# Expert weights of a mixture-of-experts layer loaded three deep in 2 KB pieces, and mLSTM rows turned inside the gate units, in a two-layer hybrid encoder

## The edit

Every expert part is stored in HBM as eight tiles of 128 rows of 512 floats, so that a load moves 2 KB pieces; before it moved rows of 16 KB. The three parts of a lane have a semaphore each, and a lane no longer waits for its last load to land: a load waits only until its slot has been read. The words of the load list (source, part, slot-free count) are packed in one. PE waits for a part through three semaphores of each lane. The rows of an iteration land in `xin`; ScalarE copies them to `xe` and issues the next load at once. The turning of the mLSTM rows goes into the eight gate units of the first round, two transposes a unit (six in the first), and `c_out` with it; the phase boundary, the clearing of `merged` and its first round of additions go. The second half of the branch weights has another place, and `h_tok` is loaded back after the gate units.

```diff
@@ SyncE, experts
-                entries = sp.value_load(tab[0:1, T_NEED + NENT - 1:T_NEED + NENT], min_val=3, max_val=NENT)
-
-                def load_lane0(n):
-                    src = l * (3 * NE) + sp.value_load(tab[0:1, bass.ds(n + T_SRC, 1)], min_val=0, max_val=3 * NE - 1)
-                    part = sp.value_load(tab[0:1, bass.ds(n + T_PART, 1)], min_val=0, max_val=2)
-                    free = sp.value_load(tab[0:1, bass.ds(n + T_FREE, 1)], min_val=1, max_val=3 * MAXI + 5)
-                    landed = sp.snap(n * 16)
-                    sp.wait_ge(lane_in[0], landed)
-                    sp.wait_ge(e_pe, free)
-                    sp.dma_start(arena[:, bass.ds(part * SLOT, SLOT)],
-                                 a["w_moe"][bass.ds(src, 1)].rearrange("o p n -> (o p) n")).then_inc(lane_in[0], 16)
...
+                experts0 = sp.value_load(tab[0:1, T_COUNT:T_COUNT + 1], min_val=1, max_val=MAXI)
+                with sp.Fori(0, experts0) as n:
+                    for r in range(3):
+                        src, at, free = entry(sp, l, 0, n * 3 + (T_ENT + r))
+                        sp.wait_ge(e_pe, free)
+                        sp.dma_start(arena[:, bass.ds(at, SLOT)].rearrange("p (k n) -> p k n", n=512),
+                                     a["w_moe"][bass.ds(src, 1)].rearrange("o k p n -> (o p) k n")).then_inc(lane_in[0][r], 16)
@@ GpSimd: the same for lane 1
@@ entry, new
+        def entry(eng, l, lane, at):
+
+            word = eng.value_load(tab[0:1, bass.ds(at, 1)], min_val=0, max_val=128 * 4 * (3 * MAXI + 8))
+            src = nc.s_assert_within(word & 127, min_val=0, max_val=3 * NE - 1, skip_runtime_bounds_check_because=WORDS)
+            part = nc.s_assert_within((word >> 7) & 3, min_val=0, max_val=2, skip_runtime_bounds_check_because=WORDS)
+            free = nc.s_assert_within(word >> 9, min_val=1, max_val=3 * MAXI + 5, skip_runtime_bounds_check_because=WORDS)
+            for value in (src, part, free):
+                eng.compute_val(value)
+            return l * (3 * NE) + src, part * SLOT + lane * WSET, free
@@ TensorE, experts
                     for lane in range(2):
-                        pe.wait_ge(lane_in[lane], need[lane] * 16)
-
-                pe.wait_ge(xe_in, 32)
+                        for r in range(3):
+                            pe.wait_ge(lane_in[lane][r], ((((need[lane] + (2 - r)) * 171) >> 9) + before[lane]) * 16)
+
+                before = [1, pe.value_load(tab[0:1, T_PAST:T_PAST + 1], min_val=1, max_val=DEPTH * MAXI + 1)]
+                pe.wait_ge(xe_ready, 1)
...
-                    pe.wait_ge(xe_in, j * 32 + 64)
+                    pe.wait_ge(xe_ready, j + 2)
@@ ScalarE, experts
                 def load_rows(j):
-                    act.dma_start(xe[0:HB, :], xs[bass.ds(j * HB, HB), :]).then_inc(xe_in, 16)
-                    act.dma_start(xe[HB:P, :], xs[bass.ds((nb + j) * HB, HB), :]).then_inc(xe_in, 16)
+                    act.dma_start(xin[0:HB, :], xs[bass.ds(j * HB, HB), :]).then_inc(xe_in, 16)
+                    act.dma_start(xin[HB:P, :], xs[bass.ds((nb + j) * HB, HB), :]).then_inc(xe_in, 16)
+
+                def rows_ready(j, first=False):
+
+                    act.wait_ge(xe_in, j * 32 + 32)
+                    if not first:
+                        act.wait_ge(e_xt, j)
+                    act.activation(xe, xin, ACT.Copy).then_inc(xe_ready, 1)
+                    act.wait_ge(xe_ready, j + 1)
+                    load_rows(j + 1)
...
                 with act.Fori(1, nb) as j:
-                    load_rows(j + 1)
                     act.wait_ge(e_pe, gate_done(j))
                     act.wait_ge(e_hid, j + 1)
                     act.activation(sil, ps[:, 0, :], ACT.Silu).then_inc(e_sil, 1)
+                    rows_ready(j + 1)
                     act.wait_ge(e_pe, up_done(j))
@@ TensorE, mLSTM rows and gates
-                pe.wait_ge(w_split_lo, NU + 1)
-                product(0, NU)
-                branch_transposes(hsum, 2 * NT, lambda i: pe.wait_ge(n_norm, NT + i + 1))
-                phase()
-                gates()
+                gates(0, True)
+                with pe.Fori(1, 3) as t:
+                    gates(t, False)
...
+            def branch_tile(u, s):
+
+                i = 1 + u // 2
+                pe.wait_ge(n_norm, NT + i + 1)
+                for x in range(2):
+                    c = 2 * (u % 2) + x
+                    mm = pe.transpose(ps[:, s + 2 + x, HALF:HALF + P], hsum[:, i, P * c:P * c + P], ident)
+                if u == 0:
+                    for c in range(4):
+                        at = HALF + P + META * c
+                        mm = pe.transpose(ps[:, s + 2, at:at + META], hsum[0:META, 0, P * c:P * c + P], ident[0:META, 0:META])
+                return mm
@@ VectorE, gates
-                c_out()
-                dve.memset(merged[:, :, :], 0.0).then_inc(gate_free, 2)
-                phase()
...
+                gate_sums(0, True)
+                with dve.Fori(1, 3) as t:
+                    gate_sums(t, False)
...
+                    if first:
+                        c_out(u, s)
+                        dve.tensor_tensor(two(merged[:, u, :]), two(sg[:, u % 2, :]), halves(s + 2), ALU.mult).then_inc(gate_free, 1)
@@ SyncE, gates
-                sp.wait_ge(n_ev, 3 * NT)
                 load_wb(0, 1)
-
-                sp.dma_start(h_tok[0:META, 0, :], h_rows[0:META, 0, :]).then_inc(h_back, 16)
-                sp.dma_start(h_tok[:, 1:NT, :], h_rows[:, 1:NT, :]).then_inc(h_back, 16)
...
+                sp.wait_ge(wb_used, 6)
+                sp.wait_ge(n_ev, 2 * NT + 8)
+                sp.dma_start(h_tok[0:META, 0, :], h_rows[0:META, 0, :]).then_inc(h_back, 16)
+                sp.dma_start(h_tok[:, 1:NT, :], h_rows[:, 1:NT, :]).then_inc(h_back, 16)
```

More of the change, by code:

```diff
@@ L57 @@
                ("thr", NTHR), ("jj", 2 * NENT), ("zero", NE), ("even", MAXI), ("lane", 1), ("it", 1), ("it0", 1),
-               ("part", 3), ("free", 3), ("base", 3), ("posg", MAXH), ("posd", MAXH), ("need", 2 * NENT)):
+               ("code", 3), ("base", 3), ("posg", MAXH), ("posd", MAXH), ("need", 2 * NENT)):
     CONST[_n] = (_at, _w)
@@ L88, in sem @@
             return ctx.enter_context(nc.semaphore(name))
+        WORDS = "the words of the load lists are made from an expert's number and constants in these ranges"
         layer_sems = []
@@ L140, in program @@
         dst = sb("dst", [P, NT, 2], U32)
-        T_SRC, T_PART, T_FREE, T_NEED = [2 * NENT * n for n in range(4)]
+        T_ENT, T_NEED = 0, 2 * NENT
         T_NI = T_NEED + 2 * NENT
-        T_PAST, T_NENT1 = T_NI + 1, T_NI + 2
-        tab = nc.alloc_sbuf_tensor_at("tab", [1, T_NENT1 + 1], I32, offset=arena_at + 4 * (6 * SLOT + 4608))
+        T_PAST, T_COUNT = T_NI + 1, T_NI + 2
+        tab = nc.alloc_sbuf_tensor_at("tab", [1, T_COUNT + 2], I32, offset=arena_at + 4 * (6 * SLOT + 4608))
         past = sb("past", [1, 1])
+        opened = sb("opened", [16, 3, 16])
         ps = ctx.enter_context(nc.psum_tensor("ps", [P, 8, 512], F32))
@@ L210, in program @@
         LF, LI, ZR, BF, BB, UF, UB, MF, MB, EF, EB = [r[0:8, :] for r in ROWS]
-        wbw = [v(X + KD * L, 4, 512), v(Z + 4 * L, 4, 512)]
+        wbw = [v(X + KD * L, 4, 512), v(W, 4, 512)]
         sg = v(Z, 2, L)
@@ L220, in program @@
         xe = v(mo, DM)
+        xin = v(mo + 5200, DM)
         xeT = v(mo + 1024, KD, P)
@@ L278, in program @@
             ("mm", "dst", "exp", "exp2", "cnt", "rank", "first", "pos", "pick", "rows", "tab", "a", "b")]
-        xe_in, ys_out = [lsem(f"moe_{n}") for n in ("xe_in", "ys_out")]
-        lane_in = [lsem("moe_lane0_in"), sem("moe_lane1_in")]
+        xe_in, xe_ready, ys_out = [lsem(f"moe_{n}") for n in ("xe_in", "xe_ready", "ys_out")]
+        lane_in = [[lsem(f"moe_lane0_in{r}") for r in range(3)], [sem(f"moe_lane1_in{r}") for r in range(3)]]
         e_xt, e_xtev, e_pe, e_sil, e_hid, e_ht, e_htev, e_ye = [lsem(f"e_{n}") for n in
@@ L291, in down_done @@
             return j * 3 + 8
-        FREE = {"pe": [(e_pe, 2)], "act": [(e_sil, 1)], "dve": [(e_hid, 1), (e_ye, 2)], "sp": [(ys_out, 32)]}
+        def entry(eng, l, lane, at):
[6 more added lines that the diff above has]
+            return l * (3 * NE) + src, part * SLOT + lane * WSET, free
+        FREE = {"pe": [(e_pe, 2)], "act": [(e_sil, 1)], "dve": [(e_hid, 1), (e_ye, 2)], "sp": [(ys_out, 32)] + [(s, 16) for s in lane_in[0]]}
         def start_free(eng, who):
@@ L558, in _ @@
         def _(pool):
+            for r in range(3):
+                pool.dma_start(opened[:, r, :], a["consts"][0:16, 0:16]).then_inc(lane_in[1][r], 16)
             end_layer(pool, "pool")
@@ L589, in _ @@
                 nb = pool.value_load(tab[0:1, T_NI:T_NI + 1], min_val=9, max_val=MAXI)
[L590 to L606, removed]
+                experts1 = pool.value_load(tab[0:1, T_COUNT + 1:T_COUNT + 2], min_val=1, max_val=MAXI)
+                with pool.Fori(0, experts1) as n:
```

(122 more changed lines are left out.)

6 lines of the change are left out of this document (1 added, 5 removed).

## What the kernel has to compute

```
# two layers; h is (528, 1024) fp32: 16 meta tokens and 512 positions
z = h @ w_in                                   # 7440 columns
out_a = diff_attention(...)                    # 528 x 512
out_b = windowed_gqa(...)                      # 528 x 512
out_c = mlstm_mixer(...)                       # h_fwd + h_bwd, normed per head, * mlstm_g * sigmoid(co)
gates = sigmoid(gz.reshape(..., 3, 1024))
merged = sum(gates[:, :, b] * (out_b_ @ w_branch[b]) for b in 0, 1, 2)
h = layer_norm(alpha * h + merged @ w_out)
# channel mixer: top-1 group of 4, then top-2 experts of its 8, each
#   (silu(x @ w_gate[e]) * (x @ w_up[e])) @ w_down[e],   w_gate, w_up: 1024 x 512, w_down: 512 x 1024, fp32
h = layer_norm(alpha * h + weighted sum of the two experts' rows)
```

## Baseline

| | |
|---|---|
| time, median of 3 | 2469.84 us (2468.72 to 2471.88) |
| the profiled execution | 2474.99 us, span 2473.3 us |
| TensorE matmul busy | 2069.5 us (84%) |
| chain that ended last | PE 69%, DMA 14%, DVE 9%, issue 3% |
| of it, the loads of expert weights | 13% |
| moved | 289.44 MB, HBM read 248.09 MB, mean 117 GB/s |
| granted TensorE clock, mean | 0.907 |

### Its profile

One profiled execution on the slowest core, in us unless ns is written; L12 is line 12 of the kernel. 1 busy time (PEld: TensorE's weight loads), 2 busy tenths in 40 slices (PEclk: granted clock), 3 DMA queues, 4 the chain that ended last, 5 costly groups with the idle time before them and its releaser, 6 DMA issues.

```text
span 2473.3 us, 33907 instructions
## 1 busy us (share of the span) xinstructions
PE 2069.5 (84%) x13034; PEld 1568.1 (63%) x13035; DVE 934.3 (38%) x2106; ACT 573.6 (23%) x1106; POOL 80.0 (3%) x151
## 2 busy tenths in 40 slices
PE   5997999979999649787955988999979999549992
PEld 5976699769999513222325976699769999513331
DVE  6557435552223600000026556435552224600006
ACT  2334443311112100000002334443311112100101
POOL 0000000100000010000010000000100000010001
PEclk9999899979999769898986999899979999769995
DMA  6170002112210088888634110002122210086323
GB/s 236 61 281 1 1 35 87 52 74 99 85 51 34 20 303 289 324 322 328 224 101 164 61 69 1 1 35 87 52 73 100 85 51 34 27 304 224 119 76 113
DMA packets 80545, 289.44 MB, mean 117 GB/s; under 512 B 7104, under 2 KB 11456, under 8 KB 72368
## 3 DMA queue, kind: packets, MB, share of 16 engines
q1 hardware_dynamic: 65616, 208.72, 23.6%
q0 software_dynamic: 7456, 55.05, 5.9%
q10 hardware_dynamic: 7360, 24.12, 3.2%
HBM read 248.09 MB, written 39.78 MB: 116 GB/s over the span
## 4 chain that ended last, share of the span: by engine, by line
PE 69%; DMA 14%; DVE 9%; issue 3%; ACT 2%; POOL 1%; DVEq 1%; SPq 0%; ACTq 0%; POOLq 0%
PE ps L642 31%; DMA arena<-in_w_moe 13%; PE ps L881 7%; PE ps L972 4%; PE ps L952 4%; PE ps L851 3%; PE ps L959 3%; PE ps L758 3%; PE ps L700 2%; PE ps L783 2%; PE ps L733 1%; PE ps L784 1%; DVE arena L1353 1%; PE ps L771 1%; DVE arena L1349 1%
## 5 line engine op out<-in xcount | busy, mean ns | idle before, releaser
L642 PE MATMUL ps<-hT_hi,w_hi 128*128 128x264 f32 x2144 | 455.1, 294 | 43.3 <-DVE w_lo L1380 22.1
L642 PE MATMUL ps<-hT_hi,w_lo 128*128 128x264 f32 x2144 | 442.1, 288 | 0.0
L642 PE MATMUL ps<-hT_lo,w_hi 128*128 128x264 f32 x2144 | 441.6, 288 | 0.0
L642 PEld LDWEIGHTS ps<-hT_hi,w_hi 128*128 128x128 f32 x2144 | 341.6, 192 | 53.5 <-issue 24.4
L642 PEld LDWEIGHTS ps<-hT_lo,w_hi 128*128 128x128 f32 x2144 | 337.9, 191 | 0.0
L642 PEld LDWEIGHTS ps<-hT_hi,w_lo 128*128 128x128 f32 x2144 | 337.5, 192 | 0.0
L1380 DVE TENSOR_TENSOR w_lo<-arena,w_hi 128x1024 fp32r<-128x1024 f32 x134 | 163.2, 1219 | 358.5 <-ACT w_hi L1260 264.7
L881 PE MATMUL ps<-arena 128*128 x768 | 183.4, 394 | 16.5 <-DVEq L369 16.5
L952 PE MATMUL ps<-arena 128*64 128x512 f32 x704 | 165.0, 624 | 26.1 <-DMA arena<-in_w_moe 20.3
L959 PE MATMUL ps<-arena 128*64 128x512 f32 x704 | 161.7, 614 | 18.2 <-DMA arena<-in_w_moe 18.2
L972 PE MATMUL ps<-arena 128*64 128x512 f32 x704 | 163.9, 620 | 13.5 <-DMA arena<-in_w_moe 6.6
(11 more groups left out here) (291 smaller groups left out, 2412.7 us busy)
## 6 DMA issues: line engine op xcount, KB each, us to landing
arena<-in_w_moe SPq DMA_DIRECT2D x42, 2048.0 KB, 8.6
arena<-in_w_in SPq DMA_DIRECT2D x28, 2048.0 KB, 7.6
arena<-in_w_moe POOLq DMA_DIRECT2D x18, 2048.0 KB, 11.3
moe_rows<-e SPq DMA_DIRECT2D x2, 6400.0 KB, 32.9
arena<-in_w_branch SPq DMA_DIRECT2D x12, 1024.0 KB, 5.1
arena<-moe_rows ACTq DMA_DIRECT2D x48, 256.0 KB, 8.5
moe_rows<-arena ACTq DMA_DIRECT2D x44, 256.0 KB, 5.6
arena<-in_w_out SPq DMA_DIRECT2D x4, 2048.0 KB, 7.7
```

Of the source, the lines that this page charges most:

```text
L642: mm = pe.matmul(ps[:, bank + b, 0:HALF], w[:, q % 2, k, :], h[:, k, HALF * b:HALF * b + HALF], start=(k == 0 and x == 0), stop=(k == KD - ...
```

## On the chip

Change in run time: -1.5%.

The changed kernel takes 2439.18 us (median; 2437.61 to 2440.42), the kernel before beside it 2470.86 us: a ratio of 0.985, 95% interval 0.9803 to 0.9897. That is 32 us by the medians and 35.5 us between the two profiled executions (2473.3 to 2437.8 us), where 66 us had been forecast. The ratio is an estimate from all executions; the quotient of the two medians is 0.987, inside its interval. The median is 1 us above the top of the stated range; the ratio applied to 2469.84 us gives 2433 us, inside it. The gain is clear of the noise but under 2%.

What follows compares the result with a forecast made beforehand. In the first layer's experts TensorE was taken as bound partly by its own products, partly by loads that come too late. Terms: 34 + 8 + 10 - 2 + 16 = 66 us, from 2470 to 2404 us, range 2375 to 2438.

Steps and rivals of the forecast that it cites:

- Gates: Gates' start, each layer: 10.2 us standing and 3.3 us slow branch product go, 5.5 us transposes come; 16 us in all.
- Start of the experts: First rows land about 5 us sooner in each layer through smaller weight pieces: 10 us, less 1 us a layer for the copy.
- First layer's experts: Three loads under way per lane and earlier rows recover 34 of 42 us of TensorE's waits; better clock gives 8 us more.
- 367 GB/s: First layer's experts: the rate a full DMA queue would allow, 308/0.84, 19% more than before.
- a better clock: First layer's experts: a TensorE that waits less should be granted more than 0.92 of its clock, 8 us.
- The rows' buffer: First layer's experts: rows asked for an iteration earlier should hardly be waited for; the later wait for rows was 7.7 us.
- Second layer's experts: The second layer's experts have few loads and add nothing more to the gain.
- The strongest counter-argument: Semaphore waits and GpSimd's pieces cost TensorE 2 us in some 22 iterations, 44 us: about 2480 us; chance of slower 0.04.

## Review

### Why the kernel gained half of what was predicted

**The main cause.** The change makes the kernel about 1.5% faster. Some 23 us of that are the gate part: with it alone the kernel took 2449.9 us against 2472.8 us, because TensorE no longer stands some 8 us a layer at a phase boundary and no longer begins the branch products at a granted clock of 0.50. Three loads under way per lane are worth as much again and more (2462.6 to 2431.6 us, 31 us, when they were added to loads of 16 KB rows), but the buffer for the rows had cost 13 us under serial loads (2449.9 to 2462.6 us) and the 2 KB pieces cost some 7 us (2431.6 to 2439 us), and what is left of TensorE's waiting for weights is bytes and not gaps: with half of the bytes of one lane's later loads left out, and the depth as it is, the kernel took 2409.1 us.

The forecast was 2404 us, at most 2438 us. That the time came out at the edge of this range and not well outside is in part luck: the first layer's experts gave 31 us less than was counted for them, and the gates gave 7 us more.

**Gates (forecast 16 us, measured 22.7 us).** The forecast took away 10.2 us of standing and 3.3 us of a slow first branch product in each layer, and added 5.5 us for the transposes. The mechanism was right, two readings were not. The 10.2 us were not all standing: TensorE turned the mLSTM rows for the first 1.9 us of them and stood for 8.35, so most of the old transposes were already in the 10.2 us. And the new ones cost less than 0.276 us each: in the trace a pair adds 0.22 us behind products that are already streaming, and the four narrow ones 0.35 us, so eight units pay 2.1 us; the row from which the 0.276 us came also gives 2.0 us for all sixteen together. The slow branch product is a matter of the clock: the granted clock was 0.50 (1.2 of 2.4 GHz) from 539 to 545 us, behind the standing, and 1.00 in the next such product, 6.82 us against 3.56. In the second layer it had taken only 5.23 us, which is part of why that layer gained 10.3 us and the first 12.5.

**Start of the experts (forecast 8 us, measured 5.8 us).** The forecast had the first rows land 5 us sooner in each layer through the smaller weight pieces, less 1 us for a copy. From the first issue of the scatter that sorts the rows to TensorE's first work on them it was 37.3 us before and 34.5 us after in the first layer, 38.2 and 35.2 us in the second. TensorE's wait is as long as before (28.6 us), since it is done with the router's lists 2.8 us sooner after that issue. The run with 16 KB rows and three loads under way shows what the small pieces do: with them that distance is 34.5 and 35.2 us, without them 42.3 and 43.3 us. With one load under way, 16 KB rows and the same copy it was 38.7 us in both layers, so the depth delays the rows by 4 to 5 us and the small pieces give back 8. This fits what the Trainium skill, page "DMA: Bandwidth & Descriptors", section "Queues, rings and completion order", says: an engine takes turns between the queues that have work for it, and finishes a packet of one before it turns to the next. The measured 8 us are this kernel's own.

**First layer's experts (forecast 34 us of waits and 8 us of clock, measured 11.2 us).** This is the step that failed. Of the 42 us of waits for weights and later rows the forecast took 34 to be recoverable. From the first to the last expert product TensorE's idle time fell from 55.2 to 44.8 us and its products took 0.8 us less. What went is the 13.5 us of later waits for rows; the waits for weights within it are 36.7 us after 35.1. The step failed in three ways.

1. It took 367 GB/s as what full engines would move, by dividing the rate of the kernel before by its DMA share. That rate belonged to rows of 16 KB. With 2 KB pieces full engines moved 348 to 351 GB/s; with 16 KB pieces and the same depth 372 to 377. The 7% between them go with 18 us of the stretch from the first to the last expert product (359.4 against 341.3 us; 356.4 us in a second profile of the changed kernel, whose engines moved 352 GB/s). The Trainium skill, page "DMA: Bandwidth & Descriptors", section "Specifications", puts the transfer size for full rate at 512 B and more; here loads in 2 KB pieces were measured slower than loads in 16 KB rows, 349 against 375 GB/s, and the measurement decides.
2. It read the weight waits as gaps between loads. In the iterations in which both lanes change experts, six parts of 2.1 MB must come, and with the rows in and out 13.6 MB; at 349 GB/s that is 39 us, where TensorE needs 22.5 us. There are three such iterations, and slots let a lane run only one part ahead. That makes a deficit of about 50 us, an estimate from these numbers. Measured from 983 to 1169 us, over six iterations: 35.6 us of waits for weights and 14.4 us of slow running, 50.0 us in all, with the engines at a share of 0.98. Deeper queues in the same slots can't take that away. With half the bytes in lane 1's later loads (the products then use old weights in the other half), and nothing else changed, the kernel took 2409.1 us, and that stretch fell by 26.8 us, the time that the 9.4 MB left out take at 349 GB/s.
3. It counted on a better clock, 8 us. The waits became fewer and longer (up to 9.8 us), and behind six of the seven TensorE again ran its next product slowly. The mean granted clock of the stretch was 0.93 before and 0.92 after:

```profile
983.48 7.04 PE L957 MATMUL ps<-arena 128*64 128x512 f32 x32
...
1016.01 9.57 PE L957 MATMUL ps<-arena 128*64 128x512 f32 x32 [9.85 <-DMA arena<-in_w_moe]
```

These two lines of TensorE's timeline are the same product one iteration apart (start, duration, idle before it): the idle 9.85 us are followed by 2.5 us of slow running, at a granted clock of 0.50 from 1016 to 1021 us.

**The rows' buffer (counted as 7.7 us saved).** Added to the serial loads it took the later waits for rows away and still made the kernel slower by the medians, 2462.6 against 2449.9 us, with intervals that overlap. In the traces waits for weights came in place of those for rows, 51.6 us after 44.7, and the products ran 7.7 us longer. Why is not isolated; a lane 0 load took 9.6 us to land in place of 8.6. With three loads under way it seems to pay: without it the changed kernel took 2450.6 us against 2438.7 us, 5 us apart by their fastest executions, but here too the intervals overlap.

**Second layer's experts (forecast 0, measured 3.1 us lost).** Here lane 0's second gate part is now waited for 6.6 us. Its load was issued at 2173.8 us, as soon as the first product had read the slot, and took 13.5 us to land, the engines being full from 2160 to 2188 us:

```profile
2187.99 8.97 PE L957 MATMUL ps<-arena 128*64 128x512 f32 x32 [6.60 <-DMA arena<-in_w_moe]
```

Before, TensorE stood 2.9 and 1.8 us in the same iteration, so this is 2.0 us of the loss. The rest is at the last down product, below.

**The strongest counter-argument** was that six semaphore waits with their arithmetic before each part cost TensorE about 2 us an iteration. Inside the loop they cost nothing that shows: an iteration without waits takes 22.5 us before and after, as the register work runs ahead of the matmuls. At the loop's ends, where nothing runs ahead, it does show. Before the last down product of each layer TensorE stood 3.3 us in the three profiles with one semaphore per lane and 4.2 us in the five with three, and in the changed kernel the product behind it ran 9.4 to 9.8 us where it took 8.8 us:

```profile
1267.45 8.78 PE L972 MATMUL ps<-arena 128*64 128x512 f32 x32 [3.26 <-issue]
```

```profile
1240.99 9.72 PE L977 MATMUL ps<-arena 128*64 128x512 f32 x32 [4.19 <-issue]
```

The first line is of the kernel before, the second of the changed one. That is 1.5 to 1.9 us a layer, not 44 us in all. The packed words of the load list came with the semaphores, so which of the two costs it is not isolated.

### What to carry to other kernels

Before counting a wait for a load as recoverable, add up the bytes that its iteration must move and divide by the rate that the engines reach when they are full, in the very piece size of the new kernel: only what is left above that is a gap that deeper queues can close. Take the three questions of a load apart (how many under way, how large the pieces, what else shares the engines), as here they were worth about -31 us, +7 us (with intervals that overlap) and, by the depth beside it, +13 or -5 us (the same). A gap of TensorE can cost more than its own length, since the product behind it may run slowly: a phase boundary at which TensorE stood 8 us was worth 10 to 12 us.

### What the runs showed of the hardware

- The rate of full DMA engines differed between pieces of 2 KB and of 16 KB: 348 to 351 GB/s with 2 KB pieces, 372 to 377 GB/s with 16 KB, each at a DMA share of 0.97 to 1.00. At the phase's start, beside the scatter of the rows, loads of 16 KB rows too moved only 358 GB/s at a share of 1.00.
- Large pieces in deep queues hold up small transfers in other queues: scatter and first load of the rows (512 KB) took 42.3 us until TensorE could turn them beside three 16 KB-row loads per lane, and 34.5 us beside the same loads in 2 KB pieces.
- GpSimd's queue did not move the 2 KB pieces one by one. Its packets went from 7456 to 14464 over the program, which for its 18 loads is 512 packets of 4 KB each in place of 128 of 16 KB; SyncE's went from 65616 to 103248, which is 1024 of 2 KB for each of its 42:

```profile
q1 hardware_dynamic: 103248, 208.72, 24.6%
q0 software_dynamic: 14464, 55.06, 6.4%
```

- Issuing one such load took GpSimd 0.88 us, where one with 16 KB rows took 0.53 us; no wait of TensorE is put down to it.
- Narrow work behind a running stream cost TensorE little: two 128x128 transposes added 0.22 us to a gate unit.
- The same standing of 3.87 us before the second gate product was followed by 9.78 us of slow running in one profile of the changed kernel and by 7.09 us at full speed in the other.
